# A hybrid decoder step on eight cores: each 1 MB piece of the weight stream is fetched by two transfers of 4 KB rows

## The chip, the cores and the metric

The kernel runs on the 8 cores of one Trainium2 chip, every core with the same program. The metric is the device time of the slowest core in microseconds. Times of single runs are given, with their median; the profile is of one further execution.

## What is computed

One layer of a decoder in float32, width D_MODEL 2048, on a prompt of 256 tokens and on 8 samples of 8 tokens each. Cut to the products with the weights, which are what the stream carries:

```python
proj = rmsnorm(x, norm_pre_mix) @ w_in          # 2048 x 9248: z | xBC | dt | glu
# SSD scan over xBC and dt, gated by z; GLU, conv(31), LayerNorm and swish over glu
mix = concat([ssd_out, conformer_out]) @ w_out  # 4096 x 2048
x = x + rmsnorm(mix, norm_post_mix)
hid = square(relu(rmsnorm(x, norm_pre_mlp) @ w_up))   # 2048 x 8192
x = x + rmsnorm(hid @ w_down, norm_post_mlp)          # 8192 x 2048
```

The outputs are the two results y and the new states of the scan and of the two convolutions.

## The kernel before

The tokens are split over the cores: a core has 32 tokens of the prompt (and reads up to 224 ahead of them, as far as the scan and the convolutions need them) and one sample. The weights are not split: every core streams all of them. On the host they are laid out as one array `w_stream` of 232 pieces, each of 128 rows by `PW` = 2048 floats, so that a row is 8 KB, a piece 1 MB, and a piece lies in one run of memory.

SyncE (SP) does the fetching. Its loop at lines 362 to 404 goes through the pieces in order. For each it waits until the buffer that the piece goes to is free, and then issues the transfer. A buffer ("slot") is one of 16 areas `raw[s]` of 1 MB; which of them may be used by which pieces changes with the stage (`RAW_SLOTS`, line 91), from 5 or 6 at the start to 15 at the end. `ring` (line 97) gives every piece its slot at build time: of the slots open to it, the one used longest ago. A slot is free when TensorE has done with its last piece, which the semaphore `used` counts. The first piece and the last three (from `Q_TAIL`, line 82, on) are fetched in four transfers of 2 KB rows each, with a semaphore for each quarter. All others are fetched by one transfer of 8 KB rows (line 400), which adds 16 to the semaphore `raw_in[s]` of its slot when it has landed.

Two readers wait for a whole piece. For pieces that are split in two float32r parts (GLU, B and X pieces) ScalarE waits in `high` (line 508), copies the piece to `whi`, and VectorE makes `wlo` from the difference (line 743); TensorE then runs three products with them. For all other pieces TensorE waits itself in `whole_ready` (line 1293), and multiplies straight from the raw piece in `block_piece` (line 1302) or `row_piece` (line 1315). Neither reader starts on part of a piece, but for the first piece and the last three.

The stages in order of time: the GLU pieces with the start (to about 130 us of the span), the B, C, X and Z pieces with the scan's preparation (to 320 us), the scan group by group with the output projection (to 395 us), and then the MLP, 64 pieces of `w_up` and 64 of `w_down`, to the end. A smaller number of other transfers (states, constants, results) go through SP and GpSimd.

Of the kernel before, what the change touches and what calls it, by code (L numbers as in the profile page):

```python
# [62 lines left out]
PW = 2048  # L63
# [33 lines left out]
def ring(slots, pieces):  # L97

    last = {}
    slot, before = {}, {}  # L100
    for i in pieces:
        free = [n for n, (first, end) in enumerate(slots) if first <= i < end]
        s = min(free, key=lambda n: last.get(n, -1))
        slot[i] = s
        before[i] = last.get(s)
        last[s] = i
    return slot, before


RAW_SLOT, RAW_BEFORE = ring(RAW_SLOTS, range(Q_END))  # L110
# [23 lines left out]
def build(nc, w_stream, w_dt, x_all, consts, cpar, xpar, hpar, npost, st_conf, st_conf_rows, st_xbc, st_ssm,  # L134
          y_out, v_out, scc_out, raw_out, hp_out, hs_out):
    with ExitStack() as ctx:
        def sem(name):
            return ctx.enter_context(nc.semaphore(name))
# [5 lines left out]
        def place(name, shape, dt=F32, at=None):  # L144
            size = -(-int(np.prod(shape[1:])) // 8) * 8
            off = top[0] if at is None else at
            if at is None:
                top[0] += size
            assert off + size <= SLAB, (name, off, size)
            return nc.alloc_sbuf_tensor_at(name, shape, dt, offset=base + 4 * off)  # L150
# [102 lines left out]
        raw = [place(f"raw{s}", [P, PW], at=o) for s, o in enumerate(raw_at)]  # L253
# [4 lines left out]
        raw_in = [sem(f"raw_in{s}") for s in range(len(RAW_SLOTS))]  # L258
# [84 lines left out]
        def last_hi(n):  # L343

            return max(i for i in SPLIT if HI_SLOT[i] == n)
# [10 lines left out]
        @block.sync  # L356
        def _(sp):
            sp.dma_start(xt[1][:], x_all[P:PRE, :]).then_inc(x_in[1], 16)
            sp.dma_start(x_res[:], x_all[PRE:TOK, :]).then_inc(x_in[2], 16)
            sp.dma_start(cst[:, 0:K_AFTER], consts[:, 0:K_AFTER]).then_inc(cst_in, 16)  # L360
            sp.dma_start(cp[:], cpar).then_inc(cp_in, 16)
            for i in range(Q_END):
                if i == 3:
                    sp.dma_start(xt[0][:], x_all[0:P, :]).then_inc(x_in[0], 16)
                if i == 6:
                    sp.dma_start(cst[:, K_AFTER:K_LEN], consts[:, K_AFTER:K_LEN]).then_inc(cst_rest_in, 16)
                s, last = RAW_SLOT[i], RAW_BEFORE[i]
                if last is not None:

                    sp.wait_ge(used, last + 1)  # L370
                elif RAW_SLOTS[s] == BEFORE_SSD:

                    sp.wait_ge(x_scaled, 2)
                elif RAW_SLOTS[s] == AFTER_DT:

                    sp.wait_ge(dt_mm, 1)
                elif RAW_SLOTS[s] == AFTER_HI:

                    sp.wait_ge(used, last_hi(2 + s - RAW_SLOTS.index(AFTER_HI)) + 1)
                elif RAW_SLOTS[s] == AFTER_CONV:  # L380

                    sp.wait_ge(conv_done, KT)
                elif RAW_SLOTS[s] == AFTER_LN:

                    sp.wait_ge(ln_silu, 1)
                elif RAW_SLOTS[s] == FROM_SSD:

                    for n in range(2):
                        sp.wait_ge(hs_out_done[n], 32)
                    sp.wait_ge(hp_out_done[1], 32)  # L390
                elif RAW_SLOTS[s] == AFTER_X:

                    sp.wait_ge(used, LAST_X + 1)
                    sp.wait_ge(xu_done, 1)
                if i == 0:
                    for n in range(4):
                        cols = slice(n * BLK, (n + 1) * BLK)
                        sp.dma_start(raw[s][:, cols], w_stream[i, :, cols]).then_inc(first_in[n], 16)
                elif i < Q_TAIL:
                    sp.dma_start(raw[s][:], w_stream[i]).then_inc(raw_in[s], 16)  # L400
                else:
                    for n in range(4):
                        cols = slice(n * BLK, (n + 1) * BLK)
                        sp.dma_start(raw[s][:, cols], w_stream[i, :, cols]).then_inc(tail_in[i - Q_TAIL][n], 16)
            for n in range(4):
                sp.wait_ge(out_done, n + 1)
                sp.dma_start(y_out[:, n * BLK:(n + 1) * BLK], tmp[:, n * BLK:(n + 1) * BLK]).then_inc(y_stored, 16)
            sp.wait_ge(y_stored, 4 * 16)
# [68 lines left out]
        def _(act):  # L477
# [27 lines left out]

            def high(i):
                s = RAW_SLOT[i]
                act.wait_ge(raw_in[s], 16 * sum(RAW_SLOT[j] == s for j in range(1, i + 1)))
                if HI_BEFORE[i] is not None:
                    act.wait_ge(used, HI_BEFORE[i] + 1)  # L510
                act.activation(whi[HI_SLOT[i]][:], raw[s][:], ACT.Copy).then_inc(hi_done, 1)  # L511
# [86 lines left out]
            for i in range(LAST_X + 1):  # L598
                if i == 0:
                    first_high()  # L600
                elif i in NTH:
                    high(i)
# [542 lines left out]
        def _(pe):  # L1145
# [144 lines left out]

            def whole_ready(i):
                t = RAW_SLOT[i]
                pe.wait_ge(raw_in[t], 16 * sum(RAW_SLOT[j] == t for j in range(1, i + 1)))

            def block_piece(i, q, bank, stands):

                whole_ready(i)
                w = raw[RAW_SLOT[i]]
                for n in range(4):
                    k = 4 * q + n  # L1300
                    at = TILE * (k % 2)
                    last = pe.matmul(ps[at:at + TILE, bank, :], stands[:, k, :], w[:, n * BLK:(n + 1) * BLK],  # L1302
                                     start=k < 2, stop=k >= KT - 2)
                last.then_inc(used, 1)

            def row_piece(i, stands, k, bank, first, final, done):

                w = raw[RAW_SLOT[i]]
                if i < Q_TAIL:
                    whole_ready(i)  # L1310
                for n in range(4):
                    at = TILE * (n % 2)
                    if i >= Q_TAIL:
                        pe.wait_ge(tail_in[i - Q_TAIL][n], 16)
                    last = pe.matmul(ps[at:at + MINE, bank(n), :], stands[:, k, :], w[:, n * BLK:(n + 1) * BLK],  # L1315
                                     start=first, stop=final)
                    if final and n < 3:
                        last.then_inc(done, 1)
                last.then_inc(used, 1)
# [353 lines left out]
```

## Time and profile before

| | us |
|---|---|
| three runs | 792.72, 795.47, 793.52 |
| median | 793.52 |
| the profiled execution, its own time | 795.43 |
| span of its slowest core (core 0) | 793.7 |
| spans of the 8 cores | 788.7 to 793.7 |
| TensorE busy on core 0 | 635.9 (80%) |
| VectorE busy | 300.7 (38%) |
| ScalarE busy | 191.9 (24%) |
| moved by the DMA engines | 252.55 MB, mean 318 GB/s |

The profile is of one execution; times within it run from the first instruction of core 0. A stretch "320:395" is from 320 to 395 us. The DMA share is the mean busy share of the core's 16 DMA engines, and the time that a packet waits for memory counts as busy. A packet here is one row of a transfer on one engine (8 KB for a whole piece, 2 KB for a quarter), and there is one record of a few bytes more for each engine and transfer, which counts under 512 B. Of the shares of the 16 engines a mean time of one packet can be worked out: share times 16 times stretch, over the number of packets.

### The profile page before, as it was taken

The page shows a single profiled execution, that of the slowest core. Times are in us where ns is not written, and L with a number is a line of the kernel's source. Part 1 is how long each engine was busy: PE and PEld are TensorE (multiplying, and loading weights), DVE is VectorE, ACT ScalarE, POOL GpSimd, SP SyncE. Part 2 cuts the span into 40 slices and gives each one's busy share as a digit, 9 for nine tenths or more (in the row PEclk, how much of TensorE's full clock was granted, in tenths as well). Part 3 has the DMA queues.
Part 4 walks back from the last instruction along what each step waited for, and adds up shares of the span by engine and source line. Part 5 has one row for each costly group of instructions (what it writes and reads, how often), then busy time and mean ns, then how long its engine had stood idle before and what let it go on. Part 6 is the DMA issues. An engine that isn't in the chain of part 4 may idle for free.

```text
span 793.7 us, 7924 instructions; the slowest of 8 cores (788.7 to 793.7 us)
## 1 busy us (share of the span) xinstructions
PE 635.9 (80%) x3276; PEld 314.5 (40%) x3276; DVE 300.7 (38%) x442; ACT 191.9 (24%) x302; POOL 15.0 (2%) x34
## 2 busy tenths in 40 slices
PE   2899979999999899999879676767666566566665
PEld 1456646877777777442233222222221111111111
DVE  4778999889975653576130000000000000000002
ACT  4787866334332531121120000000000000000001
POOL 0100000000000000101000000000000000000000
PEclk9999999999999999999979999999999999998999
DMA  9999999979999899999999999999999999999993
GB/s 257 324 340 323 346 313 279 275 252 308 341 314 310 276 315 329 311 334 310 321 334 346 336 343 331 339 339 344 338 336 343 339 340 337 344 339 339 339 332 112
DMA packets 37645, 252.55 MB, mean 318 GB/s; under 512 B 4450, under 2 KB 4578, under 8 KB 7986
## 3 DMA queue, kind: packets, MB, share of 16 engines
q1 hardware_dynamic: 36074, 246.69, 93.5%
q0 software_dynamic: 1536, 5.37, 2.2%
q8 instruction: 26, 0.43, 0.2%
q14 instruction: 9, 0.07, 0.0%
HBM read 249.21 MB, written 3.01 MB: 318 GB/s over the span
## 4 chain that ended last, share of the span: by engine, by line
DMA 47%; PE 38%; DVE 8%; issue 3%; ACT 2%; SPq 0%; DVEq 0%; ACTq 0%
DMA raw<-in_w_stream 46%; PE ps L1302 10%; PE ps L1259 5%; PE ps L1315 4%; PE ps L1260 4%; PE ps L1261 4%; DVE wlo L743 2%; PE ps L1182 2%; PE ps L1184 2%; PE ps L1183 2%; PE ps L1350 1%; ACT whi L511 1%; DMA x_res<-in_x_all 1%; ACT squares L693 1%; PE ps L1347 1%
## 5 line engine op out<-in xcount | busy, mean ns | idle before, releaser
L1315 PE MATMUL ps<-raw,hid 128*40 128x512 f32 x512 | 126.3, 611 | 68.5 <-DMA raw<-in_w_stream 68.5
L1302 PE MATMUL ps<-raw,xn 128*64 128x512 f32 x512 | 123.9, 612 | 48.3 <-DMA raw<-in_w_stream 47.6
L743 DVE TENSOR_TENSOR wlo<-raw,whi 128x2048 fp32r<-128x2048 f32 x51 | 116.1, 2286 | 35.4 <-ACT whi L511 35.3
L511 ACT ACTIVATE whi<-raw 128x2048 fp32r<-128x2048 f32 x51 | 97.3, 1911 | 20.8 <-DMA raw<-in_w_stream 20.7
L1259 PE MATMUL ps<-xhi,whi 128*128 128x264 f32 x320 | 93.4, 292 | 2.1 <-DVE wlo L743 2.1
L1315 PEld LDWEIGHTS ps<-raw,hid 128*40 128x40 f32 x512 | 28.6, 118 | 165.4 <-DMA raw<-in_w_stream 91.0
L1260 PE MATMUL ps<-xlo,whi 128*128 128x264 f32 x320 | 91.5, 286 | 0.0
L1261 PE MATMUL ps<-xhi,wlo 128*128 128x264 f32 x320 | 91.4, 286 | 0.0
L1302 PEld LDWEIGHTS ps<-raw,xn 128*64 128x64 f32 x512 | 34.0, 138 | 125.8 <-DMA raw<-in_w_stream 56.4
L1136 DVE TENSOR_TENSOR hid<-hrelu 128x160 f32<-128x160 f32 x16 | 5.2, 325 | 191.6 <-ACT hrelu L720 191.6
L1087 DVE TENSOR_TENSOR tmp<-ps,post_mlp 40x512 f32<-40x512 f32 x4 | 2.8, 688 | 184.2 <-ACT squares L693 184.1
L1259 PEld LDWEIGHTS ps<-xhi,whi 128*128 128x128 f32 x320 | 61.0, 191 | 12.9 <-issue 9.8
L1260 PEld LDWEIGHTS ps<-xlo,whi 128*128 128x128 f32 x320 | 61.0, 191 | 0.0
L1261 PEld LDWEIGHTS ps<-xhi,wlo 128*128 128x128 f32 x320 | 60.9, 190 | 0.0
L1182 PE MATMUL ps<-whi,xhi 128*70 128x512 f32 x128 | 53.7, 420 | 8.0 <-DVE wlo L743 6.4
L693 ACT ACTIVATE squares<-ps 40x512 f32<-40x512 f32 x8 | 4.7, 593 | 201.3 <-PE ps L1315 200.8
L1183 PE MATMUL ps<-whi,xlo 128*70 128x512 f32 x128 | 52.0, 406 | 0.0
L1184 PE MATMUL ps<-wlo,xhi 128*70 128x512 f32 x128 | 51.8, 405 | 0.0
L720 ACT ACTIVATE hrelu<-ps 128x160 f32<-128x160 f32 x16 | 4.9, 304 | 144.6 <-PE ps L1533 144.6
L1302 PE MATMUL ps<-raw,xu 128*64 128x512 f32 x160 | 39.5, 602 | 0.0
L887 DVE SCALAR_TENSOR_TENSOR xacc<-xe,xp,xacc 128x267 f32<-128x267 f32 x60 | 29.8, 497 | 2.1
L1302 PE MATMUL ps<-raw,conf 128*64 128x512 f32 x128 | 30.3, 600 | 0.0
(225 smaller groups left out, 547.3 us busy)
## 6 DMA issues: line engine op xcount, KB each, us to landing
raw<-in_w_stream SPq DMA_DIRECT2D x228, 1024.0 KB, 31.2
raw<-in_w_stream SPq DMA_DIRECT2D x16, 256.0 KB, 10.9
xt<-in_x_all SPq DMA_DIRECT2D x1, 1024.0 KB, 16.2
hst<-in_st_ssm POOLq DMA_DIRECT2D x4, 256.0 KB, 11.5
hs_out<-hs_new POOLq DMA_DIRECT2D x4, 256.0 KB, 9.2
hp_out<-hp_new POOLq DMA_DIRECT2D x4, 256.0 KB, 10.8
xt<-in_x_all SPq DMA_DIRECT2D x1, 768.0 KB, 5.6
cst<-in_consts SPq DMA_DIRECT2D x1, 528.0 KB, 24.7
```

Of the source, the lines that this page charges most:

```text
L511: act.activation(whi[HI_SLOT[i]][:], raw[s][:], ACT.Copy).then_inc(hi_done, 1)
L693: act.activation(squares[:], src, ACT.Square, accum_out=stat[0:MINE, col + n:col + n + 1]).then_inc(signal, 1)
L743: dve.tensor_tensor(wlo[s][:], raw[s][:], whi[HI_SLOT[i]][:].bitcast(F32), ALU.subtract).then_inc(low_done, 1)
L887: last = dve.scalar_tensor_tensor(out=out[:, 0:XOUT], in0=e[:, k:k + XOUT], scalar=xp[:, t, k:k + 1], in1=out[:, 0:XOUT], op0=ALU.mult, op ...
L1182: pe.matmul(out, xhi[:, k, GLU_AT:TOK], hi[:, cols], start=k == 0, stop=False)
L1183: pe.matmul(out, xlo[:, k, GLU_AT:TOK], hi[:, cols], start=False, stop=False)
L1184: last = pe.matmul(out, xhi[:, k, GLU_AT:TOK], lo[:, cols], start=False, stop=k == KT - 1)
L1259: pe.matmul(out, hi[:, cols], xhi[:, k, :], start=k == 0, stop=False)
L1260: pe.matmul(out, hi[:, cols], xlo[:, k, :], start=False, stop=False)
L1261: last = pe.matmul(out, lo[:, cols], xhi[:, k, :], start=False, stop=k == KT - 1)
L1302: last = pe.matmul(ps[at:at + TILE, bank, :], stands[:, k, :], w[:, n * BLK:(n + 1) * BLK], start=k < 2, stop=k >= KT - 2)
L1315: last = pe.matmul(ps[at:at + MINE, bank(n), :], stands[:, k, :], w[:, n * BLK:(n + 1) * BLK], start=first, stop=final)
```

## The change

A piece that was fetched by one transfer of 128 rows of 8 KB is now fetched by two, one for columns 0 to 1023 and one for columns 1024 to 2047. Each has 128 rows of 4 KB, which lie 8 KB apart in memory and in the slot. Both add 16 to the slot's semaphore, and the two readers wait for 32 for each piece in place of 16. The first piece and the last three stay as they were, and so do the order of the pieces, the slots, and every wait and instruction of the other engines.

```diff
                 elif i < Q_TAIL:
-                    sp.dma_start(raw[s][:], w_stream[i]).then_inc(raw_in[s], 16)
+                    for half in (slice(0, PW // 2), slice(PW // 2, PW)):
+                        sp.dma_start(raw[s][:, half], w_stream[i, :, half]).then_inc(raw_in[s], 16)
                 else:
...
             def high(i):
                 s = RAW_SLOT[i]
-                act.wait_ge(raw_in[s], 16 * sum(RAW_SLOT[j] == s for j in range(1, i + 1)))
+                act.wait_ge(raw_in[s], 32 * sum(RAW_SLOT[j] == s for j in range(1, i + 1)))
...
             def whole_ready(i):
                 t = RAW_SLOT[i]
-                pe.wait_ge(raw_in[t], 16 * sum(RAW_SLOT[j] == t for j in range(1, i + 1)))
+                pe.wait_ge(raw_in[t], 32 * sum(RAW_SLOT[j] == t for j in range(1, i + 1)))
```

## Rows read from the trace of the kernel before

**Rows 1.** The page: DMA busy tenths and GB/s in 40 slices of 19.8 us.
```profile
DMA  9999999979999899999999999999999999999993
GB/s 257 324 340 323 346 313 279 275 252 308 341 314 310 276 315 329 311 334 310 321 334 346 336 343 331 339 339 344 338 336 343 339 340 337 344 339 339 339 332 112
```

**Rows 2.** Core 0 by stretch: length, busy us of each engine (instructions), clock, DMA share, GB/s.
```profile
16.00:60.00 44.00, 38.23 (x155) 22.23 (x155) 31.82 (x40) 32.95 (x42) 3.93 (x8) 0.96 1.00 328
60.00:130.00 70.00, 65.81 (x312) 41.26 (x310) 65.88 (x73) 50.33 (x40) 0.14 (x2) 0.98 0.96 320
130.00:320.00 190.00, 187.93 (x1267) 142.46 (x1267) 136.51 (x203) 67.48 (x129) 1.40 (x3) 0.99 0.93 302
320.00:395.00 75.00, 72.13 (x370) 26.50 (x368) 40.13 (x74) 11.22 (x26) 8.66 (x17) 0.98 1.00 320
395.00:763.00 368.00, 251.03 (x1098) 76.11 (x1098) 13.10 (x37) 19.53 (x48) 0.00 (x0) 0.98 1.00 339
763.00:780.00 17.00, 11.85 (x52) 3.02 (x53) 0.00 (x0) 0.00 (x0) 0.00 (x0) 1.00 0.90 299
```

**Rows 3.** The chain of waits, late in the run: start, us, what.
```profile
607.68 68.09 DMA raw<-in_w_stream x2
675.81 0.91 PE ps L1315 x3
676.72 68.30 DMA raw<-in_w_stream x2
745.07 1.70 PE ps L1315 x7
746.77 30.84 DMA raw<-in_w_stream
777.74 6.89 PE ps L1315 x25
```

**Rows 4.** DMA in stretch 500:600: packets by size, stream queue's share, transfers and time to landing.
```profile
DMA packets 4665, 34.00 MB, mean 340 GB/s; under 512 B 518, under 2 KB 518, under 8 KB 518
q1 hardware_dynamic: 4662, 33.95, 99.8%
raw<-in_w_stream SPq DMA_DIRECT2D x33, 1024.0 KB, 34.3
```

**Rows 5.** DMA in 12:13 and then in 13:15, the fastest part of the run.
```profile
DMA packets 172, 0.46 MB, mean 457 GB/s; under 512 B 21, under 2 KB 21, under 8 KB 148
q1 hardware_dynamic: 172, 0.46, 114.5%
...
DMA packets 129, 0.85 MB, mean 426 GB/s; under 512 B 10, under 2 KB 10, under 8 KB 30
q1 hardware_dynamic: 129, 0.85, 101.1%
```

**Rows 6.** DMA in 763:785, in which all quarters of the last three pieces run.
```profile
DMA packets 2043, 5.40 MB, mean 245 GB/s; under 512 B 233, under 2 KB 233, under 8 KB 1769
q1 hardware_dynamic: 2042, 5.38, 73.0%
```

**Rows 7.** Transfers of whole pieces issued in 0:60, and in 320:794, with median time to landing.
```profile
raw<-in_w_stream SPq DMA_DIRECT2D x14, 1024.0 KB, 15.4
...
raw<-in_w_stream SPq DMA_DIRECT2D x138, 1024.0 KB, 33.5
```

**Rows 8.** SP's issues, ns min/median/max: L400 in 60:320, in 400:745; L404.
```profile
L400 SPq DMA_DIRECT2D raw<-in_w_stream x77: 327/328/997, 60.8 to 319.8; - x77
...
L400 SPq DMA_DIRECT2D raw<-in_w_stream x111: 328/2715/8394, 397.9 to 739.1; - x111
...
L404 SPq DMA_DIRECT2D raw<-in_w_stream x12: 432/2106/7106, 749.1 to 776.1; - x12
```

**Rows 9.** DMA in 763:767 and in 767:771, where the fastest engines reach the quarters.
```profile
DMA packets 183, 1.21 MB, mean 303 GB/s; under 512 B 20, under 2 KB 20, under 8 KB 40
q1 hardware_dynamic: 183, 1.21, 98.7%
...
DMA packets 392, 1.31 MB, mean 327 GB/s; under 512 B 42, under 2 KB 42, under 8 KB 296
q1 hardware_dynamic: 392, 1.31, 94.4%
```

## The prediction, made before the changed kernel ran

> **What bounds the kernel now.** I read the slices of the page first, then the same run cut at its stages, then the chain of waits, and last the DMA packets of single stretches. The slices show DMA engines busy at nine tenths or more nearly throughout, and a rate that differs: 250 to 340 GB/s up to the twentieth slice, and a steady 331 to 346 after it [rows 1]. The stages tell the two apart [rows 2]. From 130 to 320 us TensorE is busy 187.9 of 190 us while the DMA engines have a share of 0.93: that stage is TensorE's, and the stream keeps up. From 60 to 130 TensorE has 65.8 and VectorE 65.9 of 70, which is theirs as well. From 395 to 763 TensorE is busy for only 251 of 368 us and the DMA share is 1.00 at 339 GB/s: that stage is the stream's. The chain of waits says the same of it. It goes back from one transfer's landing to the issue of that transfer, over some 34 us at a time, with an us or two of TensorE between them [rows 3]. From 320 to 395 both are nearly full: TensorE 72 of 75, DMA 1.00. There the stream is refilling buffers that open, so what it is late at 395 shows in full later. I count the stream as the bound from 320 to the end, and also from 16 to 60 us, where its share is 1.00 at 328 GB/s [rows 2].
>
> So whatever the change does to the rate of the stream in these stretches moves the end by as much, and what it does elsewhere is hidden: at 0.93 the stream between 130 and 320 could lose up to 7% before it would hold TensorE up.
>
> **What the change adds.** A piece is 128 rows of 8 KB over 16 engines, 8 packets for each. It becomes 16 packets of 4 KB, and one more small completion record for each engine. The bytes stay. So the question is what 8 more packets and one more record cost an engine per piece.
>
> What an 8 KB packet costs in the steady stretch: 99.8% of 16 engines for 100 us is 1597 us, over 4662 - 518 = 4144 packets, 0.385 us each with its part of the records, against a rate of 340 GB/s [rows 4]. No packet of 4 KB in the stream is timed in this trace, so I bound it from 2 KB packets, at two loads.
>
> Upper end, the unhindered engine. In 12:13 there are 127 packets of 2 KB and 24 of 8 KB in 18.3 us of engine time, in 13:15 20 and 99 in 32.4 us [rows 5]. Both together give 0.086 us for 2 KB and 0.309 us for 8 KB. Four of the small ones take 0.343, so three more packets cost 34 ns, 11 ns each. For 8 more that is 0.09 us per piece and engine.
>
> Lower end, the loaded engine. In 763:785 there are 1769 - 233 = 1536 packets of 2 KB and 274 of 8 KB in 73.0% of 16 engines for 22 us, 257 us [rows 6]. With the 8 KB ones at 0.385 the rest is 151.5 us, 0.0986 us for a 2 KB packet; four take 0.394 against 0.385, 3 ns for each added packet, 0.025 us per piece. This is an under-estimate, as some engines were done by then and memory had less to do. By it alone most of the 11 ns hides in the 0.385 - 0.309 = 0.076 us in which a packet waits for memory anyway.
>
> I take 0.05 us, nearer to the lower end, since the steady stretch at 340 GB/s is a loaded one, but above it for the reason just told. The pieces that count are 138 issued from 320 on and 14 from the start to 60 us, 152 in all [rows 7]: 152 x 0.05 = 7.6 us, with ends of 3.8 and 13.7.
>
> Here a rule of the Trainium skill speaks against the change: the page Perfetto Trace Analysis, section DMA Optimizations, says that larger transfers use the memory's bandwidth better, and gives going from 2 KB to 4 KB or 8 KB as the example. The trace agrees in direction, with 11 and 3 ns for an added packet, and by the rule alone the time would be at the upper end, 807 us.
>
> **SP's issues** double, from 138 to 276 in the late stages. An unhindered one takes 328 ns, two 0.66 us, against 3.09 us that the engines need for a piece (8 x 0.385), so SP isn't late: no cost [rows 4, 8]. If that cover went, 0.33 us per piece, some 45 us, would show; it can't while a piece takes 3 us. In the steady stretch an issue takes 2.7 us in the median [rows 8], as SP is held up until something queued has finished. With 34.3 us from issue to landing [rows 4] over 3.09 us, 11 transfers are then queued. The hold is by number and not by bytes: the quarters, 256 KB each, are held up to 7.1 us too [rows 8]. So the queue would reach 5.5 pieces ahead, 17 us instead of 34. It is still never empty for the engine that is last, and it is the last engine that sets the end.
>
> **The end of the stream.** The engines don't run level. The first 2 KB packets start in 763:767 [rows 9], and the last whole piece lands at 746.77 + 30.84 = 777.6 us [rows 3]: the fastest engine is 11 to 14 us ahead of the slowest. In 763:780 the rate is 299 GB/s and not 339 [rows 2], which is 17 x 40 / 339 = 2 us lost to unequal ends. A queue of 17 us limits that lead, which leaves the memory to the slow engines earlier. Between 0 and 2 us can come back; I take 1.
>
> **The waits.** Both readers wait for both halves, as they waited for the whole, and the second half lands last: no gain from landing early, and no loss but the one above. The rest of the program stays.
>
> **Sum.** +7.6 - 1 = +6.6 us on the profiled execution's 795.4 gives 802.0. That execution lies 1.9 us above the median of the three runs, 793.5; by the median the sum is 800.1. I give **800 us**. With the ends: 793.5 + 3.8 - 2 = 795.3, and 793.5 + 13.7 = 807.2.
>
> **Rivals.** *Memory is the bound, not the engines.* Then the engines' 0.076 us of waiting shrink by just what the packets add, the rate stays at 340 GB/s, and the time at 793.5. For it: an engine could run 0.309 and runs 0.385. Against it: from 130 to 320 the load is 302 GB/s, 11% less, and the share still 0.93, where engines that never waited would need 302 / 424 = 0.71 (16 x 8192 bytes in 0.309 us are 424 GB/s); so the wait doesn't vanish with the load [rows 2, 5]. The Trainium skill, HBM Reference, section Access, gives each of two cores that stream at once a share of about 358 GB/s. 340 is 95% of it, near enough that the trace agrees with a bound by memory; by that rule the sum would be no change.
>
> *Shorter packets wait less (faster).* If the waits come from engines that hold each other up for the length of a packet, halving the packets lets them interleave more finely. The place is the stretch from 320 to 763. The best late slice ran at 346 GB/s against 339 [rows 1, 2]; if all of it did, 2% of 443 us or 8.9 us would go, and up to 2 us at the end: 793.5 - 10.5 = 783 us. It decides from the point at which the waits fall by more than 6 ns per 4 KB packet, half of the 11 ns that each second packet adds. Against it: the 2 KB packets, finer still, show no such fall [rows 6]. The Trainium skill, DMA: Bandwidth & Descriptors, in its section on the iDMA fabric, tells of about 702 GB/s for two cores of a pair that stream with 4 KiB rows. That is 351 each, above every late slice here; by it the 443 us would be 3.4% shorter and the time an estimated 778, and no run here shows it.
>
> *Rows that are 8 KB apart cost memory more (much slower).* The first quarters behind whole pieces look bad: in 763:771 the 274 packets of 2 KB have 123.6 us of engine time less 239 x 0.385, 0.115 us each, 17 ns more than over the whole end [rows 6, 9]. If each of the 8 packets of a first half paid that, it would be 0.13 us a piece, 20 us on top: 820.
>
> *The split does nothing*, if the transfers are cut to the same packets anyway: no, packets of 2 KB and 8 KB both stand in the trace in the sizes that the program gives [rows 5].
>
> **How the numbers follow.** Within 0.3% (about what a measurement of this kernel can tell from no change) is 791.1 to 795.9. Chances: the forecast, slower by the packets' own cost, 796 to 808, 0.45; much slower, 0.10; memory-bound and no change, 0.22; faster, 0.23. So faster 0.23, same 0.22, slower 0.55. The range goes from 785, where about half of the faster case lies, to 812, ahead of most of the slowest; that leaves out about 0.1 on either side. The cases on the forecast's own side alone give 795 to 807.
>
> **What would show it.** Right: in the stretch 500:600 of the changed kernel twice the packets, a packet at 0.195 us (0.385 / 2 plus 0.003), a rate of 334 to 337 GB/s, and 3.13 us for a piece; SP's issues at half of 2.7 us and about 17 us to landing; 130 to 320 unchanged. A rate of 340 there means that memory bounds it, 345 and more that the finer packets help, under 330 that the layout costs. Wrong in another way: if the stage before 320 becomes longer, where I have put no cost; or if the shorter queue leaves fast engines idle before 763, to be seen as a DMA share below 1.00.

## The result, and the profile after

The changed kernel takes **814.7 us** (median of 4 runs, 812.8 to 816.2) against 794.5 us of the kernel before on the same chip: a ratio of 1.025 (1.022 to 1.028), 20.2 us more. On another chip (run c_after below) it was 1.027. In some executions one die is slower, whatever the kernel, and the ratios and their intervals leave these out. The profiled execution took 813.8 us against 795.4. The spans of its cores are 802.2 to 812.0 us, where they were 788.7 to 793.7: every core is slower, and they lie further apart.

The page of the changed kernel, the counterpart of [rows 1] (slices of 20.3 us, of its slowest core, core 4):

```profile
DMA  8999998979999899999999999999999999999994
GB/s 239 284 318 288 310 320 258 300 242 271 319 336 311 300 313 323 306 297 309 334 339 331 334 328 335 334 336 329 333 329 337 329 336 336 330 337 319 343 320 151
```

The DMA engines are as busy as before, and the rate is lower at both ends of the run: 239 to 320 in the first six slices, where it was 257 to 346, and mostly 328 to 337 late, where it was 331 to 346.

Core 0 by stretch, the counterpart of [rows 2], with the same columns:

```profile
16.00:60.00 44.00, 37.03 (x141) 22.00 (x142) 28.78 (x35) 29.82 (x37) 3.94 (x8) 0.88 0.98 305
60.00:130.00 70.00, 64.55 (x305) 40.59 (x304) 63.79 (x70) 48.10 (x40) 0.14 (x2) 0.95 0.97 310
130.00:320.00 190.00, 187.92 (x1260) 140.24 (x1259) 141.34 (x207) 71.69 (x130) 1.01 (x2) 1.00 0.94 305
320.00:395.00 75.00, 72.55 (x385) 29.07 (x385) 39.83 (x73) 10.77 (x25) 9.08 (x17) 0.97 1.00 313
395.00:763.00 368.00, 253.82 (x1098) 76.15 (x1094) 13.53 (x37) 20.64 (x50) 0.00 (x0) 0.96 1.00 335
763.00:780.00 17.00, 9.60 (x41) 2.11 (x40) 0.00 (x0) 0.00 (x0) 0.00 (x0) 1.00 1.00 327
```

Two stretches stand out. From 395 to 763 it is 335 GB/s for 339, as foreseen. But from 16 to 60 it is 305 for 328, and from 60 to 130 310 for 320: at 7% and 3% less, 44 x 0.07 + 70 x 0.03 = 5.2 us on this core. Who waits for it is ScalarE, which makes `whi` of the GLU pieces. Its waits in 0:130 on core 0, by what ended them (total us, times, longest), before and then after:

```profile
ACT whi L511 <- DMA raw<-in_w_stream: 20.7, 21, 3.4
```

```profile
ACT whi L512 <- DMA raw<-in_w_stream: 28.0, 20, 3.9
```

On this core there are as many waits, and longer ones. On the eight cores they sum to 13.6 to 20.7 us before and 24.4 to 34.0 after. The GLU stage ends late for it, which the products of the first C piece show. Two rows for each kernel: its earliest and its latest core (the numbers behind the durations are the start of the first and of the last of them). Before:

```profile
L1302 PE MATMUL ps<-raw,xu x160: 592/592/644, 142.2 to 270.4; 128*64 128x512 f32 x160
...
L1302 PE MATMUL ps<-raw,xu x160: 592/592/644, 144.8 to 274.5; 128*64 128x512 f32 x160
```

After:

```profile
L1303 PE MATMUL ps<-raw,xu x160: 592/592/644, 148.7 to 276.8; 128*64 128x512 f32 x160
...
L1303 PE MATMUL ps<-raw,xu x160: 592/592/644, 154.5 to 284.2; 128*64 128x512 f32 x160
```

No core of the one reaches the other: the mean start goes from 143.4 to 151.1 us, **+7.7 us before the run is a fifth over**. From there to the last X piece it stays at that (the last product of an X piece ends at 317.9 and at 325.6 us), as TensorE bounds that stage (187.9 of 190 us busy in both).

The late stage on core 0, the counterparts of [rows 4, 8]. DMA in 500:600:

```profile
DMA packets 9181, 33.47 MB, mean 335 GB/s; under 512 B 1021, under 2 KB 1021, under 8 KB 9177
...
q1 hardware_dynamic: 9177, 33.41, 100.4%
```

SP's issues of the halves in 400:745 (ns min/median/max, and from when to when):

```profile
L401 SPq DMA_DIRECT2D raw<-in_w_stream x220: 443/1092/4985, 397.0 to 744.4; - x110
...
DMA to landing us min/median/max: 11.1/17.1/21.8
```

A packet of 4 KB takes 1.004 x 1600 / (9177 - 1021) = 0.197 us, two of them 0.394 where one of 8 KB took 0.385. The chain of waits, as in [rows 3], is still made of landings, now of some 19 us each:

```profile
704.65 19.16 DMA raw<-in_w_stream
723.81 0.14 issue
723.95 1.93 PE ps L1316 x8
725.94 19.61 DMA raw<-in_w_stream
745.59 1.94 PE ps L1316 x8
...
774.62 14.81 DMA raw<-in_w_stream
789.47 3.71 PE ps L1316 x10
```

### The profile page after: what moved, and what is told of

Same layout as the page of the kernel before. It is cut to its first block, busy times and chain, and to the rows that moved or that the text cites. A ratio compares the mean times of both kernels' runs of the same rounds, so it can differ in the third digit from the quotient of the medians.

```text
span 812.0 us, 8152 instructions; the slowest of 8 cores (802.2 to 812.0 us)
## 1 busy us (share of the span) xinstructions
PE 646.5 (80%) x3276; PEld 316.7 (39%) x3276; DVE 300.6 (37%) x442; ACT 191.3 (24%) x302; POOL 15.1 (2%) x34
## 4 chain that ended last, share of the span: by engine, by line
PE 40%; DMA 40%; SPq 8%; DVE 6%; issue 3%; ACT 3%; DVEq 0%; ACTq 0%
DMA raw<-in_w_stream 40%; PE ps L1303 10%; SPq L401 7%; PE ps L1316 6%; PE ps L1260 4%; PE ps L1261 4%; PE ps L1262 4%; PE ps L1183 2%; DVE wlo L744 2%; PE ps L1185 2%; PE ps L1184 2%; ACT whi L512 1%; PE ps L1351 1%; ACT squares L694 1%; PE ps L1348 1%
## 5 line engine op out<-in xcount | busy, mean ns | idle before, releaser
L1316 PE MATMUL ps<-raw,hid 128*40 128x512 f32 x512 | 131.3, 633 | 67.1 <-DMA raw<-in_w_stream 67.1
L1303 PE MATMUL ps<-raw,xn 128*64 128x512 f32 x512 | 126.7, 623 | 48.8 <-DMA raw<-in_w_stream 47.3
L1260 PEld LDWEIGHTS ps<-xhi,whi 128*128 128x128 f32 x320 | 61.0, 191 | 12.9 <-issue 9.8
L1183 PEld LDWEIGHTS ps<-whi,xhi 128*70 128x70 f32 x128 | 19.0, 149 | 30.6 <-DVE wlo L744 19.8
```

What stands on the lines that cost most here:

```text
L1183: pe.matmul(out, xhi[:, k, GLU_AT:TOK], hi[:, cols], start=k == 0, stop=False)
L1260: pe.matmul(out, hi[:, cols], xhi[:, k, :], start=k == 0, stop=False)
```

## The experiments

Two profiled executions of the changed kernel differ by 3.6 us in the length of the MLP (after and c_after below), so I set the stages of the runs side by side (e3 and f1 to f3 are told in the text): means over the eight cores of the first product of a C piece, of the first product of the MLP, and the MLP's length to its last product, from the profiled execution of each. The runs were made on several chips. Each ratio is to the kernel before on the same chip, while the row "before" is the profile of the first chip alone. The MLP is read from rows like these of core 0 (products with `w_up`, then with `w_down`). Before:

```profile
L1302 PE MATMUL ps<-raw,xn x512: 592/592/1116, 404.0 to 590.2; 128*64 128x512 f32 x171
...
L1315 PE MATMUL ps<-raw,hid x512: 592/592/1074, 591.7 to 786.0; 128*40 128x512 f32 x171
```

After:

```profile
L1303 PE MATMUL ps<-raw,xn x512: 592/592/1116, 408.3 to 595.4; 128*64 128x512 f32 x171
...
L1316 PE MATMUL ps<-raw,hid x512: 592/592/1075, 598.4 to 794.5; 128*40 128x512 f32 x171
```

| run | what is fetched | ratio to before (95%) | first C product, us | MLP from, us | MLP length, us |
|---|---|---|---|---|---|
| before | whole 8 KB rows | 1 | 143.4 | 401.8 | 381.8 |
| after | halves, rows 8 KB apart | 1.025 (1.022 to 1.028) | 151.1 | 411.1 | 389.0 |
| c_after | the same again | 1.027 (1.024 to 1.030) | 152.8 | 414.1 | 392.6 |
| e1_contig | two transfers, halves in one run of memory each | 1.010 (1.006 to 1.014) | 144.3 | 403.9 | 390.7 |
| e2_one | one transfer, else as e1 | 1.011 (1.007 to 1.015) | 144.7 | 404.3 | 390.6 |
| e4_glu | after, GLU pieces only | 1.007 (1.005 to 1.010) | 151.7 | 410.9 | 379.5 |
| e5_mlp | after, MLP pieces only | 1.013 (1.006 to 1.019) | 144.2 | 404.8 | 390.9 |
| e6_pitch | after, rows 12 KB apart | 1.015 (1.008 to 1.022) | 144.1 | 405.8 | 391.7 |
| e9_pitch16 | after, rows 16 KB apart | 1.020 (1.017 to 1.022) | 148.7 | 410.4 | 392.4 |
| e7_quarters | four transfers of 2 KB rows, each in one run | 1.050 (1.044 to 1.055) | 147.4 | 408.8 | 417.1 |
| e8_pad | whole rows, 9 KB apart | 0.998 (0.996 to 1.001) | 143.5 | 404.8 | 378.5 |
| e10_whole16 | whole rows, 16 KB apart | 0.999 (0.998 to 1.001) | 144.6 | 404.2 | 379.0 |
| e11_tail | before, quarters in one run | 0.999 (0.997 to 1.001) | 143.6 | 403.9 | 380.2 |
| g1_first5 | after, pieces 1 to 5 only | 1.004 (1.002 to 1.006) | 149.1 | 409.1 | 381.2 |
| g2_rest | after, GLU pieces from 6 on only | 1.005 (1.003 to 1.007) | 150.1 | 409.7 | 379.4 |
| g3_reversed | after, pieces in reversed order in memory | 1.025 (1.021 to 1.028) | 150.3 | 411.3 | 394.6 |

Read by columns, and with e7 set aside, it says two things. The MLP is 378.5 to 381.8 us long wherever it reads whole rows and 389.0 to 394.6 wherever it reads halves, whatever the halves' place in memory. The first C product is at 143.4 to 144.7 with whole rows and also with halves that lie in one run or 12 KB apart, and at 148.7 to 152.8 with halves that lie 8 or 16 KB apart.

### Layout, number of transfers, and the place of the loss

e1 lays each half of a piece in one run of memory, e2 fetches that with one transfer, e3 splits by partitions in place of columns, e4 splits the GLU pieces alone. The edits are cut here to the lines that matter. Left out are the host's laying out of `w_stream` and, where only some pieces are split, the counts that the two readers wait for.

```diff
# e1: the two halves of a piece one behind the other in memory
-sp.dma_start(raw[s][:, half], w_stream[i, :, half]).then_inc(raw_in[s], 16)
+src = bass.AP(v.tensor, v.offset + h * P * PW // 2, [[PW // 2, P], [1, PW // 2]])
+sp.dma_start(raw[s][:, h * PW // 2:(h + 1) * PW // 2], src).then_inc(raw_in[s], 16)
# e2: the layout of e1, one transfer
+src = bass.AP(v.tensor, v.offset, [[PW // 2, P], [P * PW // 2, 2], [1, PW // 2]])
+sp.dma_start(raw[s][:].rearrange("p (h c) -> p h c", h=2), src).then_inc(raw_in[s], 16)
# e3: two transfers of 64 whole rows
+for rows in (slice(0, P // 2), slice(P // 2, P)):
+    sp.dma_start(raw[s][rows, :], w_stream[i, rows, :]).then_inc(raw_in[s], 16)
# e4: only pieces below Q_BC are split
+def halved(i):
+    return i < Q_BC
```

> Two transfers of 4 KB rows for each piece, as in the change, but the host lays each half out in one run, so that the rows of a transfer follow each other in memory with nothing between. If 4 KB packets cost by their size, or if two transfers cost more than one: about 813 us, as the change (ratio to before 1.02 to 1.027). If it is the 4 KB gap between the rows that costs: 796 to 799 us, and 20:60 back near 328 GB/s.

> One transfer for each piece, as before, but made of 4 KB packets (16 for each engine), from the layout in which each half lies in one run. If the packets' size costs: 810 to 815 us and 333 GB/s in the steady stretch. If the number of transfers costs (completion records, issues, the queue that is held by number): 794 to 797 us, with issue to landing back at 34 us. If the gap between rows costs: 795 to 799 us.

> Two transfers for each piece, as in the change, but each takes 64 whole rows of 8 KB, so that the packets stay as before. If the number of transfers costs: 810 to 815 us and rates like those of the change, 300 GB/s in 20:60. If the packets' size or the gap costs: 794 to 797 us with 8 KB packets at 0.385 us in the steady stretch.

> Only the GLU pieces 1 to 31 are split, all later ones are fetched whole. If the stage to 143 us loses its 7.7 us on its own, as the times at which TensorE reaches the next stage say: 802 us (ratio 1.009 to 1.011), and every later stage as long as before. If that loss is made up later, or comes from the longer stretches: 794 to 797 us.

e1 took 805.6 us and e2 806.4 against 797.0 before: somewhat more than half of the loss is gone, and one transfer or two is the same. Both lie between what was expected for a cost of the packets and for a cost of the gap, as it is some of each. Core 0 of e1 in 16:60, columns as in [rows 2]:

```profile
16.00:60.00 44.00, 39.60 (x157) 23.21 (x157) 32.26 (x40) 32.84 (x43) 3.93 (x8) 0.92 1.00 325
```

Its DMA in 500:600:

```profile
DMA packets 9102, 33.19 MB, mean 332 GB/s; under 512 B 1011, under 2 KB 1011, under 8 KB 9098
q1 hardware_dynamic: 9098, 33.13, 99.6%
```

The same stretch 500:600 of e2, with half the completion records (505):

```profile
DMA packets 8579, 33.11 MB, mean 331 GB/s; under 512 B 505, under 2 KB 505, under 8 KB 8576
q1 hardware_dynamic: 8576, 33.06, 99.6%
```

So the late loss is there in full with 4 KB packets that lie close, and the runs show no part of SP's issues or of the records in it. The early loss is not: 325 GB/s in 16:60 where the change has 305. e4 (802.7 us) is the reverse: the late stage as before and the early loss in full at the first C piece, 8.3 us, of which some 6 reach the end (ratio 1.007). Core 0 of e4:

```profile
16.00:60.00 44.00, 35.84 (x139) 21.04 (x140) 28.44 (x35) 30.51 (x40) 3.93 (x8) 0.92 0.98 301
...
395.00:763.00 368.00, 254.85 (x1128) 77.33 (x1124) 13.52 (x37) 20.64 (x50) 0.00 (x0) 0.98 1.00 340
```

e3 was meant to keep 8 KB packets and double the transfers. Its four runs took 938 to 1064 us, which is too uneven for an interval, so it tells nothing of the question; e1 against e2 does. Its own effect is told at the end.

### The distance of the rows, and the packet's price

```diff
# e5: split only from Q_UP on
+def halved(i):
+    return i >= Q_UP
# e6: the change, with 4 KB of padding behind every row
+return np.pad(pieces, ((0, 0), (0, 0), (0, PW // 2)))
# e7: as e1 with four transfers, rows of BLK (2 KB) in one run for each
+src = bass.AP(v.tensor, v.offset + h * P * BLK, [[BLK, P], [1, BLK]])
# e8: the kernel before, 1 KB of padding behind every row
-sp.dma_start(raw[s][:], w_stream[i]).then_inc(raw_in[s], 16)
+sp.dma_start(raw[s][:], w_stream[i, :, 0:PW]).then_inc(raw_in[s], 16)
+return np.pad(pieces, ((0, 0), (0, 0), (0, PW // 8)))
```

> Only the pieces of the MLP (the last 128 but three) are split. If the packets' own cost is added wherever the stream is the bound: 125 pieces of some 0.066 us (16 packets of 0.1966 against 8 of 0.385) make 8.2 us, ratio 1.009 to 1.012, with every stage up to 392 us as before. If memory gives that back: ratio under 1.004. Together with the split of the GLU pieces alone (5.9 us) it should make up most of the change's 20 us.

> The change as it is, but the rows of a piece lie 12 KB apart in memory in place of 8 KB (4 KB of padding behind each). If the start loses its 7 us because the first halves of all rows lie at every other 4 KB of memory and the engines go through them in step, the padding spreads them, and TensorE reaches the first C piece at 144 to 146 us, as with halves in one run: 804 to 807 us. If it loses them because rows that don't follow each other cost more by themselves, it stays at 150 us or later: 813 us or more.

> Four transfers of 2 KB rows for each piece, each quarter in one run of memory. If every added packet costs the 8.6 ns that the steady stretch of the change shows: 4 packets of 2 KB take 0.410 us, the stream gains 0.2 us a piece, and the time is 820 to 828 us. If the cost of a packet is the 11 ns of an unhindered engine: 830 us. If memory sets the rate: no more than the 805 us of the halves in one run.

> The kernel before with one transfer of 8 KB rows, but the rows lie 9 KB apart in memory. If engines in step that hit the same part of memory also cost the kernel before something in its first stage (an 8 KB packet takes 0.391 us in 20:60 against 0.384 in the steady stretch): 790 to 793 us, ratio 0.995 to 0.999. If not, or if rows that don't follow each other cost by themselves: 794 to 800 us.

e6 has a gap between the halves' rows, and it is free of the early loss: first C products from 142.8 us on its earliest core to 146.0 on its latest, and 321 GB/s in 16:60. The rows of those two cores:

```profile
L1303 PE MATMUL ps<-raw,xu x160: 592/592/644, 142.8 to 272.5; 128*64 128x512 f32 x160
...
L1303 PE MATMUL ps<-raw,xu x160: 592/592/750, 146.0 to 277.8; 128*64 128x512 f32 x160
```

Core 0 of e6 in 16:60:

```profile
16.00:60.00 44.00, 39.58 (x158) 23.63 (x158) 32.47 (x41) 33.48 (x44) 3.93 (x8) 0.92 1.00 321
```

So it isn't that the rows are not next to each other, but how far apart they are. Its time, 811.2 us against 798.9, is above the 804 to 807 expected: 1.5% more than before where e1 has 1.0%, with intervals that overlap. e5 has the late loss alone (MLP 390.9 us, ratio 1.013). e7 prices the packet; its stretch 500:600 on core 0:

```profile
DMA packets 17136, 31.23 MB, mean 312 GB/s; under 512 B 1908, under 2 KB 1908, under 8 KB 17133
q1 hardware_dynamic: 17133, 31.19, 100.3%
```

A packet of 2 KB takes 1.003 x 1600 / (17133 - 1908) = 0.105 us, four of them 0.42 against 0.385. Its MLP is 37 us longer than the 379.9 us of the seven runs with whole rows there, for 24 added packets a piece; the eight with halves take 11.7 us more (391.6) for 8. That is 12.4 and 11.7 ns for each packet added to one of the 125 pieces: nearly linear. By the packets' own times on core 0 it is 12 and 9 ns. At 838.5 us e7 lies above both times expected for its price, 820 to 828 and 830. e8 (796.7 us against 798.9) has no gain from padding that the runs can tell.

### How far apart

```diff
# e9: the change, a whole row of padding behind every row
+return np.pad(pieces, ((0, 0), (0, 0), (0, PW)))
# e10: the same padding for the kernel before
# e11: the kernel before, the quarters of the first and the last three pieces laid in one run each
+sp.dma_start(raw[s][:, cols], quarter(i, n)).then_inc(first_in[n], 16)
+sp.dma_start(raw[s][:, cols], quarter(i, n)).then_inc(tail_in[i - Q_TAIL][n], 16)
```

> The changed kernel once more, on the chip of the next three runs, so that they are compared with it there. Ratio 1.02 to 1.03; TensorE reaches the first C piece at 150 to 152 us.

> The change with rows that lie 16 KB apart in memory (8 KB of padding). If a power of two as distance is what costs in the first stage, because rows in step then fall on few parts of memory, it gets worse with the larger power: TensorE reaches the first C piece at 155 us or later, ratio 1.03 or more. If only the alternation of 4 KB counts: 151 us as with 8 KB. If any padding helps, as 12 KB did: 144 us and ratio 1.012 to 1.018.

> The kernel before with one transfer of whole 8 KB rows, which lie 16 KB apart in memory. If leaving out every other 8 KB costs in the first stage as leaving out every other 4 KB does: 150 us at the first C piece, ratio 1.007 to 1.012. If a row of 8 KB reaches all parts of memory by itself: 143 to 145 us, ratio 0.997 to 1.003.

> The kernel before, with the quarters of the first and of the last three pieces each laid out in one run of memory. If the first quarters are slow because their 2 KB rows lie 8 KB apart: 0.5 to 2 us less at the ends, ratio 0.998 to 0.9995. If they are slow for another reason: 0.9995 to 1.001.

If distance counted by the power of two in it, 16 KB would be as bad as 8 KB or worse. It is milder: 148.7 us against 151.1 and 152.8, which is none of the three outcomes expected. Whole rows 16 KB apart cost nothing that the runs can tell (797.4 against 798.3). So a rule "powers of two are bad" doesn't hold here: 4 KB rows at 8 KB are the worst of those tried, at 16 KB some six tenths as bad, and at 4 or 12 KB the early stage is free of it. e11 (797.0) is no faster either: laying the quarters in one run gains nothing that the runs can tell.

### Why only the early stage

The halves lie 8 KB apart in the MLP too, and there e1 is no better than the change. Three reasons were tried. The early stage has only 5 to 7 slots (f1, f2 and f3 give the MLP 6 as well, with whole rows, with the change, and with e1's layout); the stream has only just begun (g1, g2); or it is the place of these pieces in memory (g3).

```diff
# f1 to f3: slots that open in mid-run close again at Q_UP
-AFTER_X, FROM_SSD = (LAST_X + 12, Q_END), (Q_UP + 6, Q_END)
+AFTER_X, FROM_SSD = (LAST_X + 12, Q_UP), (Q_UP + 6, Q_UP + 6)
...
# g1: halved(i) is i <= 5;  g2: 5 < i < Q_BC
# g3: the change, the stream laid out from its end
+sp.dma_start(raw[s][:, half], w_stream[Q_END - 1 - i, :, half]).then_inc(raw_in[s], 16)
```

> The kernel before, but the MLP has 6 slots in place of 15, as the GLU stage has 5 to 7, so that few transfers are queued there. It is the base for the two kernels with split pieces. The MLP (first product with w_up to the last with w_down, 382 us before) takes 382 to 395 us.

> The change with 6 slots in the MLP. If it is the short queue of the first stage (engines close together) that makes rows of 4 KB at a distance of 8 KB slow, the MLP loses what the GLU pieces lose, 6.8 us on 31 pieces or 0.22 us a piece: about 28 us more than with halves in one run and 6 slots. If it is something else of the first stage: within 4 us of halves in one run.

> Two transfers of 4 KB rows, each half in one run of memory, with 6 slots in the MLP. Only the packets' own cost is added there: 8 to 11 us more than whole pieces with 6 slots.

> Only pieces 1 to 5 are split, with the 4 KB gap of the change. In the changed kernel piece 5 lands 4.7 us later than before, and piece 28 9.2 us. If the start of the run pays by itself: piece 5 lands 4 to 5 us late and TensorE is 4 to 5 us late at the first C piece (148 us). If the later GLU pieces cause it: 144 us.

> Only pieces 6 to 31 are split. If the GLU stage pays as long as it lasts: 147 to 149 us at the first C piece. If it is the start of the run alone: 143 to 145 us. With pieces 1 to 5 alone it should add up to the 7 to 8 us of all GLU pieces.

> The change, but the pieces lie in memory in reversed order, so that the GLU pieces are read from the end of the array. If the place of the GLU pieces in memory makes 4 KB rows slow there: TensorE reaches the first C piece at 144 to 146 us, and some later stage pays instead. If it is the stage of the kernel: 150 to 153 us, and the time is that of the change (ratio 1.02 to 1.03).

With 6 slots the MLP takes 386.9 us with whole rows (f1, ratio 1.012, 1.003 to 1.021), 396.6 with the change (f2, 1.036, 1.033 to 1.040) and 397.0 with the halves in one run (f3, 1.023, 1.020 to 1.027). On cores 0 to 3 alone f2 has 396.5 and f3 396.8. A short queue costs the MLP some 7 us by itself. If it were what makes the gap dear, f2 should have taken about 28 us more than f3 there, and it took no more: refuted. (By their times f2 is 1.3% above f3, some 10 us, of which the start makes 7: 151.2 against 144.1 us at the first C piece.) g1 puts the first C product at 149.1 us and g2 at 150.1: five pieces at the start cost 5.7 us, the 26 behind them 6.7, both 7.7. So it isn't the beginning alone, and the two hide part of each other. g3 is as slow as the change early: the place in memory is refuted as well.

What the trace does show there is that the packets themselves take longer. SP's queue in 16:60 on core 0 of the changed kernel, and then of e1:

```profile
q1 hardware_dynamic: 3301, 12.55, 92.2%
...
q1 hardware_dynamic: 3549, 13.46, 93.2%
```

Over 16 engines and 44 us that is 51.7 us of engine time for each MB with the gap and 48.7 without; in 500:600 of the MLP it is 48.1 in both. A packet of 4 KB took 0.211 to 0.219 us in 16:60 on the eight cores of the changed kernel (means of a core), and 0.194 to 0.197 on those of e1.

The engines also run less level. From the first to the last of the records by which the engines report a piece done lie 4.3 us in 16:60 before, and 7.9 in the changed kernel, of which about 1.5 is the distance between the two halves; e1 has 5.4 and e6 4.6. A reader that waits for a whole piece waits for its slowest engine. But e9, with the smaller loss, has 9.3, and in 400:700 of the MLP the changed kernel has 13.0 and e1 10.0 without a loss, so the spread alone doesn't give it. Why a packet takes longer early at a distance of 8 KB, and not in the MLP, **stays open**. What else runs in the early stage, GpSimd's transfers above all, was not taken out.

## Why the prediction missed

It gave 800 us and a range of 785 to 812; 814.7 was measured.

**The step that failed** is the term for the start: 14 pieces at 0.05 us, 0.7 us, and nothing from 60 to 130. It measured 7.7 us. The prediction's own sign of this, a longer stage before 320, is what came. I had used one price for a packet in both stages, and that price leaves out where the packets' rows lie. e1 and e6 keep size and number of packets and change only that: +0.9 and +0.7 us. The stretch 60:130 I had given to TensorE and VectorE; ScalarE's waits for pieces run into it, and the stream's delay came through.

**The packets' own price** was the right mechanism and too small. I took 0.05 us a piece between 0.025 and 0.09, "nearer to the lower end". The two profiled executions alone give (389.0 - 381.8) / 125 = 0.058, the packets' times on core 0 16 x 0.197 - 8 x 0.385 = 0.072, and the fifteen runs of the table 11.7 / 125 = 0.094, just above the upper end. The unhindered packets of [rows 5], with 11 ns for an added one, were the better witness: most of an added packet's time doesn't hide in the 0.076 us of waiting for memory, as I had supposed it would.

**The sum of the two** is less sure than either. With the fifteen runs it is 7.7 + 11.7 = 19.4 us of the 20.2 measured. The two profiles by themselves give 7.7 + 1.6 + 7.2 = 16.5 on the mean of the cores (start, stages between, MLP), and the slowest core lies 4.9 us behind the mean, where it lay 3.0 behind it. Split alone, the GLU pieces cost 0.7% (e4) and the MLP pieces 1.3% (e5), 16 us together. The pieces between were not split alone, so the rest, some 4 us, stays open. What the stretch 320:395 adds, in which the prediction counted pieces too, can't be told from noise: from the last X piece to the MLP it is 83.9 us before and 85.5 after, but 84.7 to 86.0 in the other runs with whole rows there.

**The signs forecast for the steady stretch** were met: twice the packets, 0.197 us a packet for 0.195, 335 GB/s on core 0, 17.1 us to landing, 130 to 320 unchanged in length, SP no bound. SP's median issue is 1.09 us for the 1.35 foretold. The DMA share stays at 1.00 from 320 to 763, and is 0.98 for 1.00 in 16 to 60. That SP's hold goes by the number of transfers did not come out so, as told at the end.

**The gain at the end**, 1 us from more even engines, isn't shown: the spans lie further apart, not closer, and the spread of a piece's records in 700:765 is 12.9 us, 11.4 without the halves' distance, against 12.2.

**The rivals.** *Memory is the bound* fell: 2 KB, 4 KB and 8 KB packets move 312, 331 to 335 and 340 GB/s. (The share of about 358 GB/s that the prediction cites from the Trainium skill, HBM Reference, stands in its section Specifications (TRN2).) *Shorter packets wait less* fell by the same row. *Rows 8 KB apart cost memory more* named the cause of the larger miss, and its 820 us was close, but by a sum that was not this one: it put 0.13 us on every piece of 152, and the runs show some 0.25 us on each of the 31 GLU pieces and none that they can tell in the MLP. I had drawn it from the late quarters, where e11 shows nothing to gain. So it was luck that the 820 came close.

The rule of the Trainium skill that larger transfers use the memory better (Perfetto Trace Analysis, DMA Optimizations) is borne out by the rows of e7 and of the change, and by it alone the sum would have been 807. The estimate of 351 GB/s a core, worked out from the Trainium skill, DMA: Bandwidth & Descriptors, iDMA fabric section, wasn't reached with 4 KB rows: 335 with the change and 332 with rows in one run. The section Latency and other measured facts of the same page of the Trainium skill tells of rows at large power-of-two distances, 512 KiB and up, that lose rate until 4 KiB of padding restores it. The early stage agrees as far as the padding goes (e6), at a distance of only 8 KB; e9 goes the other way, with 16 KB milder than 8.

## What to carry to other kernels

Where a stream is the bound, price a cut in row length by the unhindered packet (foretold 11 ns for each added one and engine, measured 9 to 12 here), without a discount for the memory's waits. Where a piece is split by columns, count the packets and not the transfers (e2 against e1). If rows must be cut, lay the pieces out so that one transfer's rows follow each other: that alone was worth some 11 of 20 us here (e1, on another chip). And price each stage in which the stream is full apart, the short early one too, since a layout can hurt one and leave another alone.

## What the runs showed of the hardware that was not expected

Splitting by partitions is far worse than splitting by columns. The DMA in 16:60 on core 0 of e3, transfers of 64 rows of 8 KB:

```profile
DMA packets 1899, 11.21 MB, mean 255 GB/s; under 512 B 396, under 2 KB 396, under 8 KB 684
...
q1 hardware_dynamic: 1626, 10.36, 94.4%
```

255 GB/s at a full share, where whole pieces have 328. The Trainium skill (DMA: Bandwidth & Descriptors, Rules for kernel authors) says that two transfers to halves of the partitions serialize and aren't worth it; here even the fastest run of the kernel was 141 us slower for them (938.5 against 797.0). Why it costs so much was not tried.

SP's queue is not bounded by bytes, nor by the number of transfers alone. Times from issue to landing of the stream's transfers in 400:745 on core 0, before (1 MB each, 8 packets for each engine), and then of e2 (1 MB, 16 packets):

```profile
DMA to landing us min/median/max: 29.7/33.8/37.9
...
DMA to landing us min/median/max: 21.1/22.8/24.9
```

At 3.09 and 3.17 us a piece these are some 11 and 7 transfers under way. With halves (512 KB, 8 packets) a transfer takes 17.1 us and it is 11 again. So the 11 holds for transfers of 8 packets, and those of 16 fill the queue sooner. e2 had been expected at 34 us if only the number of transfers counted.
